# DeltaNet rounds: the state-free work of round j+1 is issued inside round j

**Profiler page.** The page is one execution under the profiler, slowest core; times in us unless marked ns, Lnnn a source line. Parts: engine busy times, 40 slices in busy tenths (PEclk is TensorE's granted clock), DMA queues, the critical chain, the costliest instruction groups (busy, mean ns, idle before and its releaser), DMA issues.

```text
span 2429.5 us, 34316 instructions
## 1 busy us (share of the span) xinstructions
PE 2095.9 (86%) x13849; PEld 1656.9 (68%) x13849; DVE 1358.3 (56%) x1931; ACT 1119.5 (46%) x1402; POOL 347.8 (14%) x372
## 2 busy tenths in 40 slices
PE   4699988999888999979999759967888898799995
PEld 3478633568776777567777548854688797677774
DVE  5732154364456555468888552264544564688884
ACT  3632144431144444437777542155321554477772
POOL 3020600012310000011111130330113000012110
PEclk9999899588999999969999969888988899799997
DMA  9945212000014664439999936322000274499994
GB/s 291 298 98 103 53 52 70 1 1 2 2 37 148 163 156 156 139 121 373 372 384 390 329 112 121 79 69 70 1 2 2 60 176 148 177 378 393 392 392 169
DMA packets 248383, 393.56 MB, mean 162 GB/s; under 512 B 8062, under 2 KB 131220, under 8 KB 248128
## 3 DMA queue, kind: packets, MB, share of 16 engines
q1 hardware_dynamic: 232512, 339.76, 43.9%
q0 software_dynamic: 14720, 48.78, 5.8%
q10 hardware_dynamic: 1024, 3.22, 0.4%
HBM read 370.63 MB, written 21.10 MB: 161 GB/s over the span
## 4 chain that ended last, share of the span: by engine, by line
PE 61%; DMA 13%; DVE 10%; ACT 7%; issue 5%; POOL 2%; DVEq 0%; ACTq 0%; SPq 0%; POOLq 0%
PE bank L772 30%; DMA W<-in_moe_w_gate_dram 9%; PE bank L756 3%; DVE W_R L2058 3%; PE bank L1197 2%; PE bank L921 2%; PE bank L1010 2%; PE bank L942 2%; PE bank L1199 2%; PE bank L1198 2%; PE bank L1015 2%; PE bank L994 2%; DMA W<-in_w_ada_dram 1%; PE bank L830 1%; PE bank L855 1%
## 5 line engine op out<-in xcount | busy, mean ns | idle before, releaser
L772 PE MATMUL bank<-T_R 128*128 128x512 f32 (+1 forms) x1792 | 525.5, 360 | 52.0 <-DVE T_R L1718 28.1
L2058 DVE TENSOR_TENSOR W_R<-W,T_R 128x2048 fp32r<-128x2048 f32 x192 | 430.5, 2286 | 13.8 <-ACT T_R L1576 13.3
L1576 ACT ACTIVATE T_R<-W 128x2048 fp32r<-128x2048 f32 x192 | 367.2, 1918 | 135.7 <-DMA W<-in_moe_w_gate_dram 62.1
L772 PEld LDWEIGHTS bank<-T_R 128*128 128x128 f32 x1792 | 333.4, 195 | 104.7 <-issue 36.0
L772 PE MATMUL bank<-T_R,W_R 128*128 128x512 f32 (+1 forms) x1088 | 385.7, 354 | 0.0
L772 PEld LDWEIGHTS bank<-T_R,W_R 128*128 128x128 f32 x1088 | 211.8, 195 | 25.5
L756 PE MATMUL bank<-C,T 128*128 128x128 f32 (+2 forms) x779 | 131.0, 308 | 111.5 <-DVE T L2193 32.3
L1725 DVE TENSOR_TENSOR W_R<-W,T_R 128x1024 fp32r<-128x1024 f32 x136 | 163.0, 1221 | 111.3 <-ACT T_R L1517 110.3
L1197 PE MATMUL bank<-T_R 128*128 128x512 f32 x512 | 206.1, 403 | 20.5 <-DVE W_R L2058 20.5
L756 PEld LDWEIGHTS bank<-C,T 128*128 128x128 f32 (+2 forms) x779 | 98.6, 159 | 170.2 <-issue 38.2
L1687 DVE TENSOR_TENSOR W_R<-W,T_R 128x2048 fp32r<-128x2048 f32 x48 | 109.6, 2288 | 165.1 <-ACT T_R L1340 164.9
(11 more groups left out here) (270 smaller groups left out, 3425.1 us busy)
## 6 DMA issues: line engine op xcount, KB each, us to landing
W<-in_w_in_dram SPq DMA_DIRECT2D x64, 1024.0 KB, 10.5
W<-in_moe_w_gate_dram SPq DMA_DIRECT2D x64, 1024.0 KB, 8.8
W<-in_moe_w_up_dram SPq DMA_DIRECT2D x64, 1024.0 KB, 8.5
W<-in_moe_w_down_dram SPq DMA_DIRECT2D x64, 1024.0 KB, 7.9
W<-in_w_ada_dram SPq DMA_DIRECT2D x48, 1024.0 KB, 10.1
y_rows<-T POOLq DMA_DIRECT2D x32, 512.0 KB, 6.4
W<-in_w_out_dram SPq DMA_DIRECT2D x8, 1024.0 KB, 5.8
W<-in_w_branch_na_dram SPq DMA_DIRECT2D x4, 1024.0 KB, 4.9
```

What stands on the lines that cost most here:

```text
L772: last = mm(bank[b][:, TOK - w_:TOK], a_, r_, start=(k == 0), stop=(k == n - 1))
L1576: sc.activation(flat(hi_exp(C_, q)), flat(w_view(C_, 4)), ACT.Copy).then_inc(s_hi, 1)
L2058: ve.tensor_tensor(flat(lo_view(C_, 4)), flat(w_view(C_, 4)), flat(hi_exp(C_, q)), ALU.subtract).then_inc(s_lo, 1)
```

**Old kernel.**

| what | value |
|---|---|
| time, median of 3 (lowest to highest) | 2430.43 us (2426.06 to 2434.13) |
| the profiled execution | 2431.27 us, its span 2429.5 us |
| TensorE (PE) busy | 2095.9 us, 86% of the span |
| VectorE (DVE) busy | 1358.3 us, 56% |
| ScalarE (ACT) busy | 1119.5 us, 46% |
| GpSimd (POOL) busy | 347.8 us, 14% |
| DMA, mean over the span | 162 GB/s |
| granted TensorE clock, mean | 0.912 |
| DeltaNet, first and second layer | 529.6 to 694.6 us and 1741.2 to 1900.3 us |

**Reference program.**

```python
def gated_delta_chunked(q, k, v, g, beta, s0):
    ...
    g = jnp.cumsum(g.reshape(b, h, n, DN_CHUNK), axis=-1)
    ...
    decay = jnp.exp(jnp.where(lower, g[..., :, None] - g[..., None, :], -jnp.inf))
    kb = k * beta[..., None]
    lmat = jnp.where(strict, jnp.einsum('bhncd,bhnsd->bhncs', kb, k) * decay, 0.0)
    tinv = lax.linalg.triangular_solve(eye + lmat, jnp.broadcast_to(eye, lmat.shape),
                                       left_side=True, lower=True, unit_diagonal=True)
    ...
    a_intra = jnp.einsum('bhncd,bhnsd->bhncs', q, k) * decay
    ...
    def step(state, xs):
        qg_i, kg_i, u_i, w_i, a_i, gl_i = xs
        v_new = u_i - jnp.einsum('bhcd,bhde->bhce', w_i, state)
        o = jnp.einsum('bhcd,bhde->bhce', qg_i, state) + jnp.einsum('bhcs,bhse->bhce', a_i, v_new)
        state = state * gl_i[..., None, None] + jnp.einsum('bhcd,bhce->bhde', kg_i, v_new)
        return state, o
```

**Change tried.** gB gets a bank of its own per direction (banks 0 and 1), which QK later uses too; the decay tile is one of two, by the parity of j. gB of round j+1 is issued after level 3 of round j, its M on VectorE in level 4, its exponential DT on ScalarE after that. KK of round j+1 goes into the VN bank behind dS, and L behind O. QK is issued between Y1 and Z1, AT after level 2, and GpSimd makes XT0 of both directions ahead of the scaled tiles. The state's decay (glast times S) moves from VectorE to ScalarE (4 activations of 128x128, GS), and VectorE adds dS after X0 of the next round. The lists of names that give the semaphore values are rewritten to the new order. The diff, cut to its core:

```diff
+        def dt_tile(j, d):
+            return T[:, T_WORK[d][0] if j % 2 == 0 else T_DT1 + d, :]
...
# GpSimd
-                for j, d, tt in CH:
...
+                for j in range(4):
+                    for f in (turned_start, scaled):
+                        for g in CH:
+                            if g[0] == j:
+                                f(*g)
...
# TensorE
                     def gB(j, d, tt):
...
-                        if j:
-                            pe.wait_ge(dd.sem, dd[(j - 1, "S")])
+                        if (j - 1, "AT") in dd.value:
+                            pe.wait_ge(dd.sem, dd[(j - 1, "AT")])
+                        if j:
+                            pe.wait_ge(e["da"][d].sem, e["da"][d][(j - 1, "eg")])
+                        for h in range(4):
+                            last = mm(v4(bank[d][:, :])[:, h], gdec[:, d, tt, h:h + 1].broadcast_to([P, P]), cm(f"tri{d}"), start=True, stop=True)
+                        last.then_inc(dp.next((j, "gB")), 1)
+
+                    def KK(j, d, tt):
...
                         if j:
+                            pe.wait_ge(e["da"][d].sem, e["da"][d][(j - 1, "vn")])
...
+                            last = mm(bk[0][:, h], T[:, T_DK + h, ts_], T[:, T_DK + h, ts_], start=True, stop=True)
...
-                    both(gB)
-                    both(L)
+                    if j == 0:
+                        both(gB)
+                        both(KK)
+                        both(L)
                     for k in range(1, LEVELS - 1):
                         both(Y(k))
+                        if k == 1:
+                            both(QK)
                         both(Z(k))
+                        if k == 3:
+                            for g in nxt:
+                                gB(*g)
                     both(KS)
                     both(Y6)
                     both(ZT6)
                     both(VN)
-                    both(O)
+                    for g, n_ in zip(grp, nxt):
+                        dS(*g)
+                        KK(*n_)
+                    for i, g in enumerate(grp):
+                        O(*g)
+                        if nxt:
+                            L(*nxt[i])
...
# ScalarE
+                def dn_gs(j, d, tt):
...
+                    act.wait_ge(dp.sem, dp[(j, "O") if (j, "O") in dp.value else (j, "VN")])
+                    act.wait_ge(dg.sem, dg[(j, "gl")])
+                    for h in range(4):
+                        last = sc.activation(S[:, h], S[:, h], ACT.Copy, scale=glast[:, d, h:h + 1])
+                    last.then_inc(da.next((j, "GS")), 1)
...
-                    for f in (dn_exp, dn_full, dn_y6, dn_n6, dn_vn, dn_o):
...
+                    steps = [(dn_full, grp), (dn_y6, grp), (dn_n6, grp), (dn_vn, grp), (dn_eg, nxt), (dn_o, grp)]
+                    for f, gs in ([(dn_dt, grp), (dn_eg, grp)] if j == 0 else []) + [(dn_dt, nxt)] + steps + ([(dn_gs, grp)] if j in (1, 2) else []):
...
# VectorE
-                    both(M)
-                    both(LT)
+                    if j == 0:
+                        both(M)
+                        both(LT)
                     both(X0)
+                    for g in CH:
+                        if g[0] == j - 1:
+                            S_(*g)
                     for k in range(1, LEVELS - 1):
                         both(Yk(k))
+                        if k == 4 and nxt:
+                            M(*nxt[0])
                         both(Zk(k))
+                        if k == 4 and nxt:
+                            M(*nxt[1])
+                        if k == 2:
+                            both(AT)
                     both(R)
-                    both(OS)
+                    for g in nxt:
+                        LT(*g)
+                    both(O_)
```

More of the change, by code:

```diff
@@ L58 @@
 T_REST = 40
+T_DT1 = 42
 T_WORK = ((4, 5, 6, 7, 8, 9, 10, 11), (20, 21, 22, 23, 50, 51, 52, 53))
@@ L338, in dn_pe_names @@
         def dn_pe_names(l):
[L339 to L343, removed]
-        def dn_dve_names(l):
[L346 to L350, removed]
@@ L352, in dn_act_names @@
-        def dn_act_names(l):
-            return {d: [(j, w) for j, dd, tt in CH if dd == d for w in ("eg", "DT", "F", "Y6", "N6", "vn", "O")
-                        if w != "O" or need_o(l, tt) and j % 2 == 0] for d in range(2)}
+            out = []
+            for d in range(2):
+                g, n = {j: tt for j, dd, tt in CH if dd == d}, [(0, "gB"), (0, "KK"), (0, "L")]
+                for j in range(4):
+                    o_ = need_o(l, g[j])
+                    for k in range(1, LEVELS - 1):
+                        n += [(j, f"Y{k}")] + ([(j, "QK")] if o_ and k == 1 else []) + [(j, f"Z{k}"), (j, f"ZT{k}")]
+                        n += [(j + 1, "gB")] if k == 3 and j < 3 else []
+                    n += ([(j, "KS")] if j else []) + [(j, "Y6"), (j, "ZT6"), (j, "VN")]
+                    n += [(j, "dS"), (j + 1, "KK")] if j < 3 else []
+                    n += ([(j, "O")] if o_ else []) + ([(j + 1, "L")] if j < 3 else [])
+                out.append(n)
@@ new lines, in dn_pe_names @@
+            return out
+        def dn_dve_names(l):
+            out = []
+            for d in range(2):
+                g, n = {j: tt for j, dd, tt in CH if dd == d}, [(0, "M"), (0, "LT")]
+                for j in range(4):
+                    n += [(j, "X0")] + ([(j - 1, "S")] if j else [])
+                    for k in range(1, LEVELS - 1):
+                        m_ = [(j + 1, "M")] if k == 4 and j < 3 else []
+                        n += [(j, f"Y{k}")] + (m_ if d == 0 else []) + [(j, f"X{k}"), (j, f"XT{k}")] + (m_ if d == 1 else [])
+                        n += [(j, "AT")] if k == 2 and need_o(l, g[j]) else []
+                    n += ([(j, "R")] if j else []) + ([(j + 1, "LT")] if j < 3 else [])
+                    n += [(j, "O")] if need_o(l, g[j]) and j % 2 else []
+                out.append(n)
+            return out
@@ new lines, in dn_act_names @@
+        def dn_act_names(l):
+            out = []
+            for d in range(2):
+                g, n = {j: tt for j, dd, tt in CH if dd == d}, [(0, "DT"), (0, "eg")]
+                for j in range(4):
+                    n += ([(j + 1, "DT")] if j < 3 else []) + [(j, "F"), (j, "Y6"), (j, "N6"), (j, "vn")]
+                    n += [(j + 1, "eg")] if j < 3 else []
+                    n += ([(j, "O")] if need_o(l, g[j]) and j % 2 == 0 else []) + ([(j, "GS")] if j in (1, 2) else [])
+                out.append(n)
+            return out
@@ L409, in build @@
             e["da"] = [on(f"dn_act{d}", dn_act_names(l)[d]) for d in range(2)]
-            e["dg"] = [on(f"dn_pool{d}", [(j, w) for j, dd, tt in CH if dd == d for w in ("kgl", "XT0", "qg", "gl", "kg") if w != "qg" or need_o(l, tt)])
+            e["dg"] = [on(f"dn_pool{d}", [(j, w) for j, dd, tt in CH if dd == d for w in ("XT0", "kgl", "qg", "gl", "kg") if w != "qg" or need_o(l, tt)])
                        for d in range(2)]
@@ L662, in _, with turned_start, scaled @@
                     pool.wait_ge(e["convp"].sem, e["convp"][i])
-                for j, d, tt in CH:
+                def turned_start(j, d, tt):
+                    dd, dp, dg = e["dd"][d], e["dp"][d], e["dg"][d]
+                    L_, XTc, masks = v4(T[:, T_WORK[d][2], :]), c4(T[:, T_WORK[d][3], 256:512]), cmc(f"lev0{1 - d}")
+                    if j:
+                        last_ = (j - 1, "O") if (j - 1, "O") in dp.value else (j - 1, "dS")
+                        pool.wait_ge(dp.sem, dp[last_])
+                    pool.wait_ge(dd.sem, dd[(j, "LT")])
+                    for b in range(2):
+                        own = slice(64 * b, 64 * b + 64)
+                        link(pool, "pool", gp.tensor_tensor(XTc[own], L_[own, :, own], masks[own], ALU.mult))
+                    gp.tensor_tensor(XTc, cmc("identc"), XTc, ALU.subtract).then_inc(dg.next((j, "XT0")), 1)
+                def scaled(j, d, tt):
                     dd, da, dp, dg = e["dd"][d], e["da"][d], e["dp"][d], e["dg"][d]
                     wt = [T[:, T_WORK[d][i], :] for i in range(8)]
-                    DT, EG, QG, KGL = wt[0], wt[1], wt[6], wt[7]
+                    DT, EG, QG, KGL = dt_tile(j, d), wt[1], wt[6], wt[7]
                     last = 127 if d == 0 else 0
@@ L671, in _ @@
                         pool.wait_ge(dp.sem, dp[(j - 1, "dS")])
[L672 to L675, removed]
                     pool.wait_ge(da.sem, da[(j, "DT")])
@@ L679, in _ @@
                                      ALU.mult).then_inc(dg.next((j, "kgl")), 1)
[L680 to L686, removed]
+                    pool.wait_ge(da.sem, da[(j, "eg")])
                     if need_o(l, tt):
@@ L693, in _ @@
                     gp.tensor_tensor(v4(EG), T[:, T_DK:T_DK + 4, ts_], v4(EG), ALU.mult).then_inc(dg.next((j, "kg")), 1)
+                pool.wait_ge(e["tpc"].sem, e["tpc"][11])
+                pool.wait_ge(e["nrm"].sem, e["nrm"][15])
```

(137 more changed lines are left out.)

13 lines of the change are left out of this document (8 added, 5 removed).

**Estimate beforehand.** TensorE, busy most of both DeltaNet stages, was taken as the bound. Six boundaries at 2.5 + 2.5 us give 30 us, first rounds 8 us: 2430 - 38 = 2392 us, range 2370 to 2412.

**Outcome.** Change in run time: -1.5%.

The changed kernel takes 2394.53 us (median of 4 runs, 2390.4 to 2397.24) against 2432.23 us (4 runs, 2426.06 to 2434.13): ratio 0.9848, 95% interval 0.9824 to 0.9872, 37.7 us less. The profiled execution took 2395.94 us, its span is 2394.1 us, its mean granted clock 0.924 (0.912 before).

A forecast was written before the change was run, and what follows sets the result against it.

The forecast's parts named there:

- only TensorE's idle time and the low clock in the DeltaNet stages could be won: DeltaNet stages: no matmul removed, so only 43.6 us of TensorE idle and low-clock time (granted 0.88, 0.87) can go.
- a round boundary's 4.8 us of idle time would fall to 1.3 us: Last dS to first Z product: walk issued ahead beside V and O products leaves about 1.3 us idle; net 2.5 us.
- the moved decay would cost 1 us a round in the levels: Doubling levels: VectorE's decay work, 1.4 us a direction, falls where TensorE had no idle time; charged 1 us a round.
- the first round of each layer: First round of each layer: QK and GpSimd scaling leave the walk, about 4 us each, 8 us in all.
- the low clock behind each boundary: After each boundary: clock 0.60 for 7.6 us loses 2.5 us a round; most expected back with TensorE busier.
- The slower case: Doubling levels: moved work makes gaps, clock stays low, 60 us lost against 30 won, near 2460 us; slower 0.04.

**Why the prediction was right in its sum and wrong in its cause.**

The main cause of the measured 37.7 us is the new order of the work within a round, not the issue of the next round's work ahead (the look-ahead). With the look-ahead undone alone, the kernel took 2386.1 us against 2431.8 before, a gain of 45.7 us. With the look-ahead kept and the old order within a round put back (QK and AT ahead of the first level, GpSimd finishing one direction before the other), it took 2426.7 us, a gain of 5.1 us, whose interval includes no change, and 32.2 us more than the changed kernel. The gate banks, the second decay tile and the state's decay on ScalarE are the same in all three. AT is Q K^T times the decay; kgl is the key tile scaled by the decay; Z1 is the first Z product of a round.

- The time: 2392 us forecast, 2394.5 measured. A gain of 38 us was forecast and 37.7 came. That the two agree so closely is in part luck: 30 of the 38 us were booked on round boundaries relieved by the look-ahead and 8 on the new order in the first rounds, while the runs show 45.7 us from the kernel without the look-ahead and 8 to 10 us that the look-ahead takes back.
- That only TensorE's idle time and the low clock in the DeltaNet stages could be won, and nothing behind would take it back: right. The stages became 37.2 us shorter, the rest 1.7 us longer. TensorE's idle time in them fell by 19.4 us, the busy time of the same matmuls by 17.7 us.
- That a round boundary's 4.8 us of idle time would fall to 1.3 us because the serial walk (decay, exponential, L, X0, GpSimd's products) is issued ahead, 2.5 us net: this step failed, not in what is left but in what removes it. From the last V product to the next Z product TensorE was idle for 4.85 us before (608.29 to 626.64 us), for 0.86 us in the changed kernel, and for 0.94 us with the look-ahead undone: the look-ahead's share is 0.1 us. The whole walk takes 14.6 us without it, where it was 18.4. AT, moved into the levels, costs 1.05 us there: 2.7 us won. With the look-ahead it takes 12.6 us, and AT, gB and M in the levels take 1.05 + 1.98 + 1.05 us: 1.7 us won. What the walk had lost before was mostly a queue: VectorE's AT of direction 1 waited 2.4 us for GpSimd's kgl, which stood behind all of direction 0's chain. Regrouping GpSimd's queue alone, in the kernel before, gave 14.8 us, and took 17.2 of the 44.3 us of TensorE's idle time in the profiled execution.
- That the moved decay would cost 1 us a round in the levels: right for M (1.05 us with the hand-overs), but AT's 1.05 us was not charged, and nothing was left at the boundary for the look-ahead to win in return. gB (1.98 us) only changed its place: TensorE pays for it in the levels and no longer at the boundary, where M waited for it.
- That the first round of each layer, where QK and GpSimd's scaling leave the walk, wins 4 us: right, 13.20 us before (529.57 to 542.77) and 9.51 after (529.15 to 538.66). But there is no look-ahead in a first round, so this was the worth of the new order, and it was due in every round. The prediction had the right cause at hand and booked it for two rounds of eight.
- That the low clock behind each boundary costs 2.5 us and would come back as TensorE gets busier: right, 15 us forecast and 17.7 measured, but this too is not the look-ahead's doing: without it the busy time falls by 22.3 us. Filling the idle stretches of the kernel before with needless matmuls raised the clock from 0.88 and 0.87 to 0.99 and made it 20.3 us faster.
- The slower case, gaps in the levels that keep the clock low, did not come as a whole, but a trace of it is there: in the first layer gB inside the levels took 3.3 and 3.6 us in two rounds, at granted clocks of 0.56 and 0.53, where it takes 1.98 us at the high clock. The stage of the first layer is 7.0 us longer with the look-ahead than without, that of the second 0.8 us; why the clock fell there, these runs don't show.

Left open: how the rest of the new order's gain divides among AT's place, QK's place, the exponential eg behind DT and the state's decay on ScalarE, which were not run one by one. GpSimd's regrouping alone has 14.8 of 45.7 us and, in the profiled execution, left the clock low (0.87 and 0.89); with the others, and without the look-ahead, it stays up (0.98 and 0.97). The sum of idle time doesn't explain that: in the first layer's stage it is 11.8 us after the regrouping alone and 11.2 us in the kernel without the look-ahead. Which of the other moves keeps the clock up is not shown; QK, 1.98 us of 128x128 matmuls now right ahead of the first Z product, is a candidate, as the needless matmuls at that place brought the clock back.

**What to carry to other kernels.**

Ahead of a look-ahead across rounds, look for the wait within the round that comes from the order of a queue: here an operand ready late on GpSimd, behind work that is needed much later, held VectorE and through it TensorE. Work moved out of a boundary lands somewhere: here M, moved to a place where TensorE had no idle time, cost about 1 us a round, while the boundary it left was idle for 0.9 us with or without the move. And price idle time of TensorE twice: once as itself, and once for the clock of the matmuls behind it. In the changed kernel the second was worth about as much as the first (17.7 and 19.4 us), but it need not follow: with GpSimd's queue alone regrouped, 17.2 us of idle time went in the profiled execution and the busy time did not fall.

**What was not expected of the hardware.**

The clock of the kernel before fell behind a boundary (613.71 to 626.64 us) in which no single wait of TensorE was longer than 2.8 us; 4.8 of its 12.9 us were idle. Its longest, in brackets:

```profile
626.64 1.06 PE L1010 MATMUL bank<-T 64*64 64x32 f32 x16 [2.77 <-DVE T L1930]
```

With GpSimd's queue alone regrouped, no wait of TensorE in the first layer's stage was longer than 0.7 us, and the stage's granted clock was still 0.87 (the waits of Y for X0, the longest of them: us in all, times, longest):

```profile
PE bank L1005 <- DVE T L1930: 5.5, 8, 0.7
```

Behind the boundary at 626.64 us of the kernel before the granted clock was 0.60 over 7.6 us of work in which TensorE was never idle, and 1.00 in the 9.2 us behind it. Needless work in the waits was repaid at once: 15 matmuls a round, about 3.3 us by 0.22 us each, shortened the two stages by 21.8 us. In the changed kernel low stretches still come and go in the first layer: these windows of it are gB of round 3, issued behind level 3 of round 2 with no wait of TensorE in it, and the work of round 2 behind it.

```profile
625.41:629.02 3.61, 3.61 (x18) 3.39 (x20) 0.48 (x2) 0.00 (x0) 0.00 (x0) 0.53 0.02 5
629.02:645.00 15.98, 14.79 (x281) 14.05 (x281) 7.45 (x23) 6.61 (x14) 0.00 (x0) 1.00 0.01 2
```

Ahead of it stood a wait of 1 us for AT. In the second layer the same place ran at the high clock (1.98 us at 1808.64), with the same wait ahead; why the one fell and the other did not, these runs don't show.
